# Gated short convolution in a decoder trunk: the gated product moved to feature layout by VectorE block transposes, with the splits of the stage reordered

**Trace summary.** The page is one execution under the profiler, slowest core; times in us unless marked ns, Lnnn a source line. Parts: engine busy times, 40 slices in busy tenths (PEclk is TensorE's granted clock), DMA queues, the critical chain, the costliest instruction groups (busy, mean ns, idle before and its releaser), DMA issues.

```text
span 924.3 us, 12988 instructions
## 1 busy us (share of the span) xinstructions
PE 914.2 (99%) x4188; PEld 756.3 (82%) x4188; DVE 729.3 (79%) x1287; ACT 445.4 (48%) x625; POOL 27.8 (3%) x53
## 2 busy tenths in 40 slices
PE   9999999999999999999999999999999999999997
PEld 6888888888888888888888888888788888888885
DVE  6988788768657988887889878887866689788884
ACT  7453534456344544435355354444666473444433
POOL 1000000000000000000010000000411000000000
PEclk9999999999999999999999999999999999999999
DMA  9766574447634675665457657465520187475631
GB/s 307 242 214 195 174 230 150 152 163 269 227 126 147 208 222 164 212 196 181 146 174 242 213 166 227 152 218 191 180 94 13 53 284 263 161 220 167 205 113 46
DMA packets 122101, 168.83 MB, mean 183 GB/s; under 512 B 8588, under 2 KB 98772, under 8 KB 122068
## 3 DMA queue, kind: packets, MB, share of 16 engines
q1 hardware_dynamic: 121792, 168.09, 56.0%
q10 hardware_dynamic: 276, 0.30, 0.1%
HBM read 167.31 MB, written 1.05 MB: 182 GB/s over the span
## 4 chain that ended last, share of the span: by engine, by line
PE 96%; DMA 1%; DVE 1%; ACT 1%; issue 0%; POOL 0%; SPq 0%; POOLq 0%; ACTq 0%
PE acc L1215 31%; PE proj L1199 20%; PE proj L1201 20%; PE proj L1200 20%; PE tp L1252 1%; PE proj L1276 1%; PE tp L1265 1%; PE acc L1446 1%; PE acc L1420 1%; PE proj L1420 1%; DMA raw_in<-in_attn_w_qkv 1%; PE tp L1446 1%; DMA raw_in<-in_w_ff_in 0%; DVE in_lo L783 0%; PE tp L1432 0%
## 5 line engine op out<-in xcount | busy, mean ns | idle before, releaser
L1199 PE MATMUL proj<-in_hi,xT_hi 128*128 128x512 f32 x840 | 329.4, 392 | 0.2 <-issue 0.2
L1201 PE MATMUL proj<-in_hi,xT_lo 128*128 128x512 f32 x840 | 327.0, 389 | 0.0
L1200 PE MATMUL proj<-in_lo,xT_hi 128*128 128x512 f32 x840 | 326.8, 389 | 0.0
L783 DVE TENSOR_TENSOR in_lo<-raw_in,in_hi 128x1024 fp32r<-128x1024 f32 x208 | 245.6, 1220 | 42.9 <-ACT in_hi L461 42.6
L461 ACT ACTIVATE in_hi<-raw_in 128x1024 fp32r<-128x1024 f32 x208 | 208.7, 1051 | 15.4 <-PE proj L1201 4.6
L855 DVE STREAM_TRANSPOSE scratch<-gated 32x128 f32<-32x128 f32 x640 | 193.5, 302 | 8.3
L1201 PEld LDWEIGHTS proj<-in_hi,xT_lo 128*128 128x128 f32 x840 | 157.7, 188 | 33.1
L1199 PEld LDWEIGHTS proj<-in_hi,xT_hi 128*128 128x128 f32 x840 | 157.7, 188 | 32.8 <-issue 0.8
L1200 PEld LDWEIGHTS proj<-in_lo,xT_hi 128*128 128x128 f32 x840 | 157.8, 188 | 32.6 <-issue 0.2
L510 ACT ACTIVATE hT_hi<-scratch 128x512 fp32r<-128x512 f32 x40 | 25.3, 633 | 259.1 <-DVE scratch L855 259.1
L790 DVE TENSOR_TENSOR out_lo<-raw_out,out_hi 128x1024 fp32r<-128x1024 f32 x96 | 113.3, 1220 | 4.1 <-ACT out_hi L469 4.0
(11 more groups left out here) (126 smaller groups left out, 454.7 us busy)
## 6 DMA issues: line engine op xcount, KB each, us to landing
raw_in<-in_w_ff_in SPq DMA_DIRECT2D x344, 256.0 KB, 6.0
raw_out<-in_w_ff_out SPq DMA_DIRECT2D x88, 512.0 KB, 5.2
raw_in<-in_conv_w_in SPq DMA_DIRECT2D x24, 512.0 KB
raw_in<-in_attn_w_qkv SPq DMA_DIRECT2D x12, 512.0 KB
raw_out<-in_conv_w_out SPq DMA_DIRECT2D x8, 512.0 KB, 5.7
raw_out<-in_attn_w_o SPq DMA_DIRECT2D x8, 512.0 KB, 4.0
scratch<-in_w_ff_in SPq DMA_DIRECT2D x8, 256.0 KB
x<-in_x SPq DMA_DIRECT2D x2, 512.0 KB, 5.0
```

Of the source, the lines that this page charges most:

```text
L783: dve.tensor_tensor(in_lo[:, slot, 2 * q:2 * q + 2, :], raw[:, 2 * q:2 * q + 2, :], in_hi[:, slot, 2 * q:2 * q + 2, :].bitcast(F32), ALU.s ...
L1199: pe.matmul(proj[t][:, :], x_hi, in_hi[:, slot, k, :], start=(k == 0), stop=False)
L1200: pe.matmul(proj[t][:, :], x_hi, in_lo[:, slot, k, :], start=False, stop=False)
L1201: last = pe.matmul(proj[t][:, :], x_lo, in_hi[:, slot, k, :], start=False, stop=(k == KD - 1))
```

**Old kernel.**

| | before |
|---|---|
| median of the runs | 926.78 us |
| profiled execution's own time | 926.85 us |
| span of that execution in the trace | 924.3 us |
| TensorE (PE) busy | 914.2 us, 99% |
| VectorE (DVE) busy | 729.3 us, 79% |
| ScalarE (ACT) busy | 445.4 us, 48% |
| chain that ended last | PE 96%, DMA 1%, DVE 1%, ACT 1% |
| granted TensorE clock, share of full | 0.999 |

**Task.**

```python
def short_conv_mixer(h, w_in, conv_k, w_out):
    gate_b, gate_c, u = jnp.split(h @ w_in, 3, axis=-1)
    z = gate_c * u
    zp = jnp.pad(z, ((0, 0), (CONV_WIDTH - 1, 0), (0, 0)))
    conv = conv_k[0] * zp[:, 0:S]
    for tap in range(1, CONV_WIDTH):
        conv = conv + conv_k[tap] * zp[:, tap:tap + S]
    return (gate_b * conv) @ w_out
```

**Patch.** The 16 TensorE transposes of z (`transpose_z`) and the four ScalarE copies of their results are gone. VectorE makes `z_feat` from `z_tok` with 16 block transposes for each half, each of 32 partitions x 256 elements. The queues are reordered around it: on VectorE the first two down splits come one step later, `taps(0)` stands between the two z rows of half 1, `taps(1)` after the first half of y, and the third down split ahead of the second half of y (on ScalarE too); the fourth alternates with the next stage's last two input pieces. The load of unit 4 is issued ahead of the load of the second down unit. Two waits of `transpose_b` and one of the z rows change with it.

```diff
@@ sync
-                    for q in (1, 2, "out0", 3, "out1", 4, 5):
+                    for q in (1, 2, "out0", 3, 4, "out1", 5):
@@ scalar
-                    def z_to_features(half, t):
-                        act.wait_ge(z_ps, 2 * half + t + 1)
-                        act.activation(z_feat[:, half * HALF:(half + 1) * HALF, 2 + t * P:2 + (t + 1) * P],
-                                       tp4[t], ACT.Copy).then_inc(z_feat_ready, 1)
                     unit(3, everything)
                     c_rows(1, 2, 0)
-                    z_to_features(0, 0)
-                    z_to_features(0, 1)
                     c_rows(1, 2, 1)
+                    unit(4, everything)
                     split_out(o + 1, (o + 1) % 2)
-                    unit(4, everything)
                     unit(5, everything)
                     c_rows(2, 4, 0)
-                    z_to_features(1, 0)
-                    z_to_features(1, 1)
                     c_rows(2, 4, 1)
...
                     c_rows(3, 5, 1)
+                    split_late_out(s, 2)
                     y_hi_conv(1, 0)
                     y_hi_conv(1, 1)
-                    split_late_out(s, 2)
                     split_late_out(s, 3)
@@ vector
                         if half == 1:
-                            dve.wait_ge(z_ps, t + 1)
+                            dve.wait_ge(z_feat_ready, 1)
...
+                    def z_to_features(half):
+
+                        dve.wait_ge(z_ready, 2 * half + 2)
+                        ks = slice(half * HALF, (half + 1) * HALF)
+                        for b in range(P // Q):
+                            for a in range(P // Q):
+                                last = dve.transpose(
+                                    z_feat[a * Q:(a + 1) * Q, ks, 2:2 + SEQ].rearrange("p k (t n) -> p k t n", t=NT)[:, :, :, b * Q:(b + 1) * Q],
+                                    z_tok[b * Q:(b + 1) * Q, :, :].rearrange("p t (k n) -> p k t n", k=HALF)[:, :, :, a * Q:(a + 1) * Q])
+                        last.then_inc(z_feat_ready, 1)
...
                     unit(2, everything)
                     z_rows(0, 1, 0)
                     z_rows(0, 1, 1)
+                    unit(3, everything)
+                    z_to_features(0)
                     split_out(o, o % 2)
-                    unit(3, everything)
-                    taps(0)
-                    split_out(o + 1, (o + 1) % 2)
                     unit(4, everything)
                     z_rows(1, 3, 0)
+                    taps(0)
                     z_rows(1, 3, 1)
                     unit(5, everything)
-                    taps(1)
-
-                    split_in(next_u, next_u % 2, (0, 1))
+                    split_out(o + 1, (o + 1) % 2)
+                    z_to_features(1)
                     y_rows(0, 0)
                     y_rows(0, 1)
                     y_lo_conv(0, 0)
                     y_lo_conv(0, 1)
-                    split_in(next_u, next_u % 2, (2, 3))
+                    taps(1)
+                    split_in(next_u, next_u % 2, (0, 1))
+                    split_late_out(s, 2)
                     y_rows(1, 0)
                     y_rows(1, 1)
                     y_lo_conv(1, 0)
                     y_lo_conv(1, 1)
-                    split_late_out(s, 2)
-                    split_late_out(s, 3)
+                    split_in(next_u, next_u % 2, (2,))
+                    split_late_out(s, 3, (0,))
+                    split_in(next_u, next_u % 2, (3,))
+                    split_late_out(s, 3, (1,))
@@ tensor
-                    def transpose_z(half, t):
-                        pe.wait_ge(z_ready, 2 * half + t + 1)
-                        if half == 1:
-                            pe.wait_ge(z_feat_ready, t + 1)
-                        transpose_rows(z_tok[:, t, :], t, z_ps)
-
                     def transpose_b(half, t):
                         pe.wait_ge(c_ready, 4 + 2 * half + t + 1)
-                        if half == 0:
-                            pe.wait_ge(z_feat_ready, 2 + t + 1)
-                        else:
+                        if half == 1:
                             pe.wait_ge(y_f_ready, t + 1)
                         transpose_rows(c_tok[:, t, :], t, b_ps)
...
                     unit(2, 0, (z_ready, 1))
-                    transpose_z(0, 0)
-                    transpose_z(0, 1)
                     unit(2, 1, (z_ready, 2))
...
                     unit(4, 0, (z_ready, 3))
-                    transpose_z(1, 0)
-                    transpose_z(1, 1)
                     unit(4, 1, (z_ready, 4))
```

More of the change, by code:

```diff
@@ L266, in build @@
         z_ready = sem("z_ready")
-        z_ps = sem("z_ps")
         z_feat_ready = sem("z_feat_ready")
@@ L971, in z_rows @@
                                                  op0=ALU.mult, op1=ALU.mult).then_inc(z_ready, 1)
+                    def z_to_features(half):
[7 more added lines that the diff above has]
+                        last.then_inc(z_feat_ready, 1)
                     def taps(half):
-                        dve.wait_ge(z_feat_ready, 2 * half + 2)
+                        dve.wait_ge(z_feat_ready, half + 1)
                         dve.wait_ge(pads_ready, 1)
```

**Effect.** About level: a run takes 0.28% less time than it did.

| | before | after |
|---|---|---|
| median of the runs | 926.87 us | 924.27 us |
| ratio, 95% interval | | 0.9972 [0.9965, 0.9979] |
| profiled execution's own time, span | 926.85, 924.3 us | 925.67, 923.4 us |
| PE, DVE, ACT busy | 914.2, 729.3, 445.4 us | 912.8, 742.8, 444.4 us |

The account below looks back on a forecast made before the run. The prediction took TensorE's gapless queue to bound the kernel: 926.8 us less 1.75 us for the removed transposes gives 925.0, plus 0.2 us for small waits 925.2 us, range 923.9 to 927.7 us.

Parts of the forecast that it names:

- The ScalarE copies: Convolution stage, ScalarE: the copies that go with the transposes of z were off the path; no time counted for them.
- a group of 8 transposes: TensorE queue, convolution stage: removing each group of z transposes saves 0.87 us, 1.75 us for both.
- the wide VectorE transpose: VectorE, making z: each 32x256 transpose takes 434 ns, 7.0 us a half, 14 us in all.
- VectorE to stay ahead: Second half's z rows: first ready near 233.8 us, needed near 235.1; second near 239.8, needed near 240.5; margins near 1 us.
- about 1 us for y too: Hand-over of y to TensorE in the convolution stage: similar positive margin, about 1 us.
- the 0.2 us added for small waits: Allowance in the sum: 0.2 us added to 925.0 us, giving 925.2 us.
- the late down weights: Down units: third split starts some 1.5 us earlier, and the load behind it, as much as TensorE runs ahead.
- strongest way to slower: Wide VectorE transpose costs 604 ns, each half 2.7 us later, TensorE waits about 3 us: 928.0 us; no separate chance given.

**Why the prediction was right, and the terms it missed.**

Main cause. The convolution stage is bound by TensorE's queue, which stands still for no more than some 0.2 us of the stage in the kernel before, and the change takes 16 transposes out of that queue; the stage fell from 92.73 to 90.68 us in the traces, and the kernel from 926.87 to 924.27 us. With 16 transposes that nobody reads put back on TensorE in the changed kernel, the stage was 92.49 us and the kernel took 926.76 us: 1.81 us of the stage's 2.05 us is those instructions. The other 0.23 us is the new order: with it alone, and z through TensorE, the stage was 92.50 us. The ScalarE copies were off the path, as the prediction said: they are gone in the first of these two kernels and there in the second, and the stages differ by 0.01 us.

The first matmul behind the first group of transposes of z in the kernel before:

```profile
219.55 0.48 PE L1199 MATMUL proj<-in_hi,xT_hi 128*128 128x512 f32 x1
```

- The prediction put a group of 8 transposes at 0.87 us, from the start of the group to the start of the second matmul behind it, less one matmul; 1.75 us for both. Put back, the two groups cost 1.81 us. What made it right was to read starts and not durations: the record of the group, at 218.76 us, is 1.03 us long, but the matmul behind it starts after 0.79 us, in the line above. The Trainium skill, page Perfetto Trace Analysis, section Tensor Engine Instruction (MATMUL, LD_WEIGHTS), says that the end in such a record is estimated from the instruction's size and a delay and not observed. The records here overlap (0.39 us long, 0.23 us apart), which fits that but doesn't show it.
- It put the wide VectorE transpose at 434 ns, by 302 ns for the narrow one and 1.03 ns for each further element. The traced mean is 435 ns (6.96 us for 16), and 16 in a row take 7.17 us, 0.2 us more than the 7.0 us of the sum.
- It expected VectorE to stay ahead by 0.6 and 0.7 us, about 1 us, where TensorE takes the banks of the two z rows of the second half. The trace has 1.0 and 1.5 us. It expected about 1 us for y too; the low part of y for its first half and first token block is ready at 256.2 us, and the down units start at 258.95, so that margin is 2.7 us.
- The term that failed is the 0.2 us added for small waits. No such wait appeared, and the prediction left out a wait that was already there: the matmuls of the last down weights had started 0.06 us behind their split, in steps 0.2 us too long. The new order, with its earlier third split, removed it. With 1.81 us for the transposes and 0.23 us for that wait, the forecast of 925.2 would have been 924.8 us. The gain measured in the time is 2.6 us (interval 1.9 to 3.2), 0.55 us more than the stage's 2.05; the interval holds both. The traces don't place that rest: only the attention stage differs by some tenths, 89.44 us after and 89.62 before, and with 89.63 to 90.15 in the other four traces it varies as much without the change. Where those 0.55 us come from stays open.
- It said that the late down weights, the third and fourth down units, would keep pace, since their third split starts some 1.5 us earlier, as much as TensorE runs ahead. The way was right and the size too small: counted from the stage's first mark, that split starts 3.9 us earlier. The move was needed: with the third down split put back behind the second half of y in the changed kernel, TensorE waited 1.15 us for the last piece, and the stage was 92.01 us against 90.68. In the kernel before, a like order cost 0.2 us; it costs 1.3 us once TensorE comes 1.8 us sooner.
- Its strongest way to slower was that each transpose costs 604 ns, so that VectorE is late in both halves and the time is 928.0 us. That price didn't come (435 ns). VectorE can be late by its order instead: with the transposes placed right ahead of the taps in the kernel before and nothing else moved, the kernel took 932.22 us. TensorE waited 5.0 us, in the first half alone, and its clock then stood at half for 4 us, which cost 2.0 us more.

By work, the trade is a bad one: VectorE takes 7.17 us for the eight 128x128 blocks that cost TensorE 0.9 us. The rules in the Trainium skill's page VectorE: DVE Perf Modes (section Rules for kernel authors) name TensorE for a 128x128 transpose where PSUM can hold the result. By the price the traces agree; by the time of this kernel the measurement decides the other way, since TensorE sets the end and VectorE was busy for 61.65 of the stage's 92.73 us.

**What to carry to other kernels.**

Where one engine's queue never stands still, price what leaves it by the distance from start to start, and what arrives elsewhere at nothing, as long as each result still lands ahead of the bound engine; check that at every hand-over, with that engine's new, earlier times. An engine that sets the end and gets faster can turn hand-overs that were just in time into waits, as the last down weights show here: free the buffer for such a load earlier by at least what was gained. Idle share is not enough: the same 14 us of VectorE work were free in one order, and in another the stage was 7 us longer (97.73 against 90.68 us).

**What the runs showed of the hardware.**

In the kernel with the transposes right ahead of the taps, TensorE stood still for 5.0 us, from 235 to 240 us. Its granted clock fell within the wait (0.92 on average from 234 to 238 us, 0.50, the lower of its two levels, from 238 to 242) and stayed at 0.50 for 4 us after the work was back at 240.01 us; matmuls started every 0.43 us, and every 0.23 us again from 244.33 us on. A wait of 1.15 us, in the kernel with the third split put back, left the clock at 1.00. The mean of 0.92, and one of 0.73 from 242 to 246 us, come from windows that straddle a step: in windows of 1 us the same trace has 1.00 up to 237 us, 0.68 in the next, 0.50 from 238 to 244, 0.90 in the next, and 1.00 again. The Trainium skill, page TensorE: Matmul & The Clock Gate, section Part 1: The HAM clock gate (the "warmup" mystery), gives the clock of the idle and of the busy engine as 1.2 and 2.4 GHz, which fits the 0.50 and the 1.00 here.
